# Twelve raw weight slots in the mixer instead of ten, with the mixer's tiles packed into shared memory

### What does this kernel compute?

```python
h = x @ w_in; c_q, c_kv, k_r, gate_b, gate_c, x_c = split(h)
q = rms_norm(c_q) @ w_uq;  k_nope, v = split(rms_norm(c_kv) @ w_ukv)
attn_out = causal_attention(rope(q), [k_nope, rope(k_r)], v)   # 8 heads
conv_out = gate_b * causal_dwconv(gate_c * x_c, conv_w)        # 1024 channels, 3 taps
x = layer_norm(ALPHA * x + concat(attn_out, conv_out) @ w_out)
g, u = split(causal_dwconv(x @ w_gate_up, ffn_conv_w))         # 5632 channels each
x = layer_norm(ALPHA * x + (silu(g) * u) @ w_down)
```

### What was edited?

`RAW` goes from 10 to 12 and `MORE` from 4 to 2. To make room, tiles of the mixer share memory: the attention's output `oct_` lies in `res`, `pick_r` in the tile of `cqh` and `cql`, `mask_r` in that of the cosines and sines, `krt` in `gain`, and the mixer's result `mixh`/`mixl` in `xth`/`xtl`, except the first half of the convolution, which gets tiles of its own (`conv0h`, `conv0l`). Waits, products and the order of the work stay as they are.

```diff
--- before.py
+++ after.py
@@ -67,12 +67,12 @@
 Q_MAX = max(b - a for a, b in zip(Q_CUT, Q_CUT[1:]))
 
 
-RAW = 10
-MORE = 4
+RAW = 12
+MORE = 2
 EARLY = 4
 LATE = 3
+SPLIT = 4
 WARM_LN = 10
-SPLIT = 4
 STAGE = 2048
 SPREAD_FROM = 4
 OUT_GROUPS = (2, 0, 1, 3)
@@ -199,35 +199,33 @@
         with ExitStack() as mixer_only:
             def mx_sb(name, shape, dt=F32):
                 return sb(name, shape, dt, mixer_only)
-            res = mx_sb("res", [ROWS, D_MODEL])
-            mixh = mx_sb("mixh", [P, KT, ROWS], F32R)
-            mixl = mx_sb("mixl", [P, KT, ROWS], F32R)
+            res_room = mx_sb("res", [P, D_MODEL])
+            xth = mx_sb("xth", [P, KT, XROWS], F32R)
+            xtl = mx_sb("xtl", [P, KT, XROWS], F32R)
+            conv0h = mx_sb("conv0h", [P, 4, ROWS], F32R)
+            conv0l = mx_sb("conv0l", [P, 4, ROWS], F32R)
             turned = mx_sb("turned", [P, 2, HEADS * ROPE])
             cqt = mx_sb("cqt", [P, QT, ROWS])
-            cqh = mx_sb("cqh", [P, QT, ROWS], F32R)
-            cql = mx_sb("cql", [P, QT, ROWS], F32R)
-            qrt = mx_sb("qrt", [ROPE, Q_ALL])
-            qat = mx_sb("qat", [P, KVT, Q_ALL])
-            kvg = mx_sb("kvg", [P, KV_RANK])
-            ones_row = mx_sb("ones_row", [1, P])
-            cosines, sines = (mx_sb(n, [P, GROUPS, ROPE]) for n in ("cosines", "sines"))
             pos = mx_sb("pos", [P, GROUPS], I32)
             pos_f = mx_sb("pos_f", [P, GROUPS])
             q_sq = mx_sb("q_sq", [ROWS, 3])
             kv_sq = mx_sb("kv_sq", [P, 3, TT])
             soft = mx_sb("soft", [Q_MAX, 4, BLOCKS])
-            mx_sb("mixer_rest", [P, 48])
-
-
-            oct_ = mx_sb("oct", [P, KVT, Q_ALL])
-            xth = mx_sb("xth", [P, KT, XROWS], F32R)
-            xtl = mx_sb("xtl", [P, KT, XROWS], F32R)
-            mask_r = mx_sb("mask_r", [ROWS, SEQ], F32R)
-            pick_r = mx_sb("pick_r", [ROWS, Q_ALL], F32R)
+
+
+            qrt = mx_sb("qrt", [ROPE, Q_ALL])
+            qat = mx_sb("qat", [P, KVT, Q_ALL])
+            kvg = mx_sb("kvg", [P, KV_RANK])
+            ones_row = mx_sb("ones_row", [1, P])
+            cq_split = mx_sb("cq_split", [P, 2, QT, ROWS], F32R)
+            with ExitStack() as turning:
+                cosines, sines = (sb(n, [P, GROUPS, ROPE], F32, turning) for n in ("cosines", "sines"))
+            with ExitStack() as masking:
+                mask_r = sb("mask_r", [ROWS, SEQ], F32R, masking)
+            mx_sb("turning_room", [P, 2 * GROUPS * ROPE])
             angles = mx_sb("angles", [P, 4, GROUPS, ROPE])
             ctok = mx_sb("ctok", [P, TT, KV_RANK])
             ct = mx_sb("ct", [P, KVT, SEQ])
-            krt = mx_sb("krt", [ROPE, SEQ])
             qnt = mx_sb("qnt", [P, Q_ALL])
         with ExitStack() as ffn_only:
             def ff_sb(name, shape, dt=F32):
@@ -258,6 +256,13 @@
 
 
 
+        res = res_room[0:ROWS, :]
+        oct_ = res_room[:, 0:KVT * Q_ALL].rearrange("p (r n) -> p r n", r=KVT)
+        cqh, cql = cq_split[:, 0], cq_split[:, 1]
+        pick_r = cq_split[0:ROWS].rearrange("p s k n -> p (s k n)")
+        mixh, mixl = (v[:].rearrange("p k n -> p (k n)")[:, 0:12 * ROWS].rearrange("p (k n) -> p k n", n=ROWS)
+                      for v in (xth, xtl))
+        krt = gain[0:ROPE, SEQ:2 * SEQ]
         mask_in = gain[0:ROWS, 0:SEQ]
         prob = bias[0:Q_MAX, :].rearrange("p (b n) -> p b n", n=SEQ)
         gated = cqt
@@ -396,6 +401,10 @@
 
             if k in cuts(s)[:-1]:
                 nc.tensor.wait_ge(split_lo, pieces_to(s, cuts(s).index(k)))
+
+        def conv_rows(conv0, v, half):
+
+            return v[:, 8:12, :] if half else conv0[:]
 
         def ln2_part(i):
 
@@ -518,6 +527,10 @@
             def rows_of(v, g, a=0, b=None):
                 return lambda k: v[:, 4 * g + k, a:b]
 
+            def mixed(v, conv0, g):
+
+                return rows_of(conv0, 0) if g == 2 else rows_of(v, min(g, 2))
+
             def stage_of_x(s, g, dst, a):
 
                 products(dst, s, rows_of(xth, g, a, XROWS), rows_of(xtl, g, a, XROWS), g == 0,
@@ -525,7 +538,7 @@
 
 
             pe.wait_ge(zeros_ready, 1)
-            zeros = mixh[:].rearrange("p k n -> p (k n)")[:, 0:512]
+            zeros = cq_split[:].rearrange("p s k n -> p (s k n)")[:, 0:512]
             for _ in range(WARM_FIRST):
                 pe.matmul(bank(B_ACC[0]), zeros[:, 0:P], zeros, start=True, stop=True)
 
@@ -716,14 +729,14 @@
                 if n == 0:
                     pe.wait_ge(*((conv_lo, 1), (ov_lo, 1), (ov_lo, 2), (conv_lo, 2))[i])
                 g = OUT_GROUPS[i]
-                products(bank(B_OUT[n])[0:ROWS, :], S_OUT + j, rows_of(mixh, g), rows_of(mixl, g), i == 0,
+                products(bank(B_OUT[n])[0:ROWS, :], S_OUT + j, mixed(mixh, conv0h, g), mixed(mixl, conv0l, g), i == 0,
                          i == 3).then_inc(stage_used, 1)
                 attention(24 + j)
                 if j == 1:
                     turn_b(1)
 
 
-            idle_with = mixh[:].rearrange("p k n -> p (k n)")[:, 0:512]
+            idle_with = xth[:].rearrange("p k n -> p (k n)")[:, 0:512]
             for _ in range(WARM_LN):
                 pe.matmul(bank(B_X1T[0]), idle_with[:, 0:P], idle_with, start=True, stop=True)
 
@@ -911,7 +924,7 @@
 
             def high_of_conv(half):
                 act.wait_ge(conv_full, half + 1)
-                act.copy(mixh[:, 8 + 4 * half:12 + 4 * half, :], gated[:]).then_inc(conv_hi, 1)
+                act.copy(conv_rows(conv0h, mixh, half), gated[:]).then_inc(conv_hi, 1)
 
             def mixer(j):
                 if j == 2:
@@ -1063,7 +1076,7 @@
             def after(s):
                 split_low(s + SPLIT)
 
-            dve.memset(mixh[:].rearrange("p k n -> p (k n)")[:, 0:512].bitcast(F32), 0.0).then_inc(zeros_ready, 1)
+            dve.memset(cq_split[:].rearrange("p s k n -> p (s k n)")[:, 0:512].bitcast(F32), 0.0).then_inc(zeros_ready, 1)
             dve.memset(ones_row[:], 1.0)
             dve.memset(eps[:, 0:1], LN_EPS)
             dve.memset(eps[:, 1:2], RMS_EPS).then_inc(set_up, 1)
@@ -1208,8 +1221,8 @@
 
             def low_of_conv(half):
                 dve.wait_ge(conv_hi, half + 1)
-                at = slice(8 + 4 * half, 12 + 4 * half)
-                dve.tensor_tensor(mixl[:, at, :], gated[:], mixh[:, at, :].bitcast(F32), ALU.subtract).then_inc(conv_lo, 1)
+                dve.tensor_tensor(conv_rows(conv0l, mixl, half), gated[:], conv_rows(conv0h, mixh, half).bitcast(F32),
+                                  ALU.subtract).then_inc(conv_lo, 1)
 
             def mixer(j):
                 if j == 2:
```

### Where does the old version spend its time?

The page is one execution under the profiler, slowest core; times in us unless marked ns, Lnnn a source line. Parts: engine busy times, 40 slices in busy tenths (PEclk is TensorE's granted clock), DMA queues, the critical chain, the costliest instruction groups (busy, mean ns, idle before and its releaser), DMA issues.

```text
span 615.6 us, 6568 instructions; the slowest of 8 cores (606.0 to 615.6 us)
## 1 busy us (share of the span) xinstructions
PE 566.3 (92%) x2583; PEld 359.6 (58%) x2583; DVE 514.2 (84%) x459; ACT 406.9 (66%) x332; POOL 0.2 (0%) x4
## 2 busy tenths in 40 slices
PE   8899989999999979999999999899898897888883
PEld 6885665565765645665666565555645555454452
DVE  3788977756778889999998999897888879888796
ACT  4559864654558677777767776666666666666662
POOL 0000000000000000000000000000000000000000
PEclk9999998999999999999999999999899999999998
DMA  8999999997799999999999999999999999999971
GB/s 260 317 344 341 343 334 336 341 345 259 259 293 338 348 342 349 342 323 341 345 348 345 334 324 342 347 343 343 336 324 340 342 347 340 342 338 329 350 257 34
DMA packets 29458, 198.58 MB, mean 323 GB/s; under 512 B 3435, under 2 KB 3948, under 8 KB 6066
## 3 DMA queue, kind: packets, MB, share of 16 engines
q1 hardware_dynamic: 29268, 197.91, 94.9%
q10 hardware_dynamic: 160, 0.26, 0.1%
HBM read 197.64 MB, written 0.52 MB: 322 GB/s over the span
## 4 chain that ended last, share of the span: by engine, by line
DMA 39%; PE 36%; DVE 16%; ACT 5%; issue 2%; SPq 1%; DVEq 0%; ACTq 0%
PE psum L514 25%; DMA raw<-in_w_down 22%; DVE wl L372 12%; DMA raw_more<-in_w_down 11%; DMA raw<-in_w_mix 5%; ACT wh L367 4%; PE psum L808 2%; DMA raw<-in_x_all 2%; PE psum L642 1%; PE psum L618 1%; PE psum L784 1%; DVE y L1361 1%; PE psum L602 1%; PE psum L619 1%; DVE y_tap L1358 1%
## 5 line engine op out<-in xcount | busy, mean ns | idle before, releaser
L372 DVE TENSOR_TENSOR wl<-raw,wh 128x2048 fp32r<-128x2048 f32 (+4 forms) x157 | 327.5, 2104 | 75.2 <-ACT wh L367 74.7
L367 ACT CAST wh<-raw 128x2048 fp32r<-128x2048 f32 (+4 forms) x157 | 274.1, 1760 | 132.0 <-PE psum L514 48.8
L514 PE MATMUL psum<-wh,x1h 128*66 128x512 f32 x352 | 140.2, 398 | 9.7 <-DVE wl L372 7.7
L514 PE MATMUL psum<-wl,x1h 128*66 128x512 f32 x352 | 138.5, 394 | 0.0
L514 PE MATMUL psum<-wh,x1l 128*66 128x512 f32 x352 | 138.5, 393 | 0.0
L372 DVE TENSOR_TENSOR wl<-raw_more,wh 128x2048 fp32r<-128x2048 f32 x40 | 91.1, 2288 | 12.4 <-ACT wh L367 11.9
L367 ACT CAST wh<-raw_more 128x2048 fp32r<-128x2048 f32 x40 | 75.9, 1905 | 28.6 <-DMA raw_more<-in_w_gate_up 14.2
L514 PEld LDWEIGHTS psum<-wh,x1h 128*66 128x66 f32 x352 | 48.1, 137 | 54.9 <-DVE wl L372 14.6
L808 PE MATMUL psum<-wh,acts 128*128 128x512 f32 x168 | 68.7, 409 | 4.3 <-DVE wl L372 4.3
L514 PEld LDWEIGHTS psum<-wh,x1l 128*66 128x66 f32 x352 | 47.9, 136 | 33.3
L808 PE MATMUL psum<-wl,acts 128*128 128x512 f32 x168 | 66.6, 397 | 0.0
(11 more groups left out here) (179 smaller groups left out, 473.3 us busy)
## 6 DMA issues: line engine op xcount, KB each, us to landing
raw<-in_w_gate_up SPq DMA_DIRECT2D x63, 1024.0 KB, 30.9
raw<-in_w_down SPq DMA_DIRECT2D x31, 1024.0 KB, 33.3
raw_more<-in_w_gate_up SPq DMA_DIRECT2D x25, 1024.0 KB, 32.7
raw<-in_w_mix SPq DMA_DIRECT2D x24, 1024.0 KB, 25.9
raw<-in_w_out SPq DMA_DIRECT2D x13, 1024.0 KB, 7.5
raw_more<-in_w_down SPq DMA_DIRECT2D x12, 1024.0 KB, 30.5
raw<-in_w_q SPq DMA_DIRECT2D x4, 1024.0 KB, 23.7
raw<-in_w_uq SPq DMA_DIRECT2D x3, 1024.0 KB, 25.9
```

The source lines that it names most:

```text
L367: nc.scalar.copy(wh[:, s % SPLIT, a:b], raw_of(s)[:, a:b]).then_inc(split_hi, 1)
L372: nc.vector.tensor_tensor(wl[:, s % SPLIT, a:b], raw_of(s)[:, a:b], wh[:, s % SPLIT, a:b].bitcast(F32), ALU.subtract).then_inc(split_lo, 1)
L514: ins = pe.matmul(dst, v(k), w[:, k, :], start=(first and k == 0 and q == 0), stop=(last_ and k == 3 and q == 2))
```

### What were the times without the change?

| | before |
|---|---|
| time, median of 3 (lowest to highest) | 617.12 us (616.88 to 629.33) |
| profiled execution: its time, its span | 617.37 us, 615.6 us |
| spans of the 8 cores | 606.0 to 615.6 us |
| busy: PE, DVE, ACT | 566.3, 514.2, 406.9 us |
| moved by DMA | 198.58 MB, mean 323 GB/s |
| DMA share of the chain of waits | 39% |

### What was expected?

The prediction took weight transfers, 198.58 MB per core at about 340 GB/s, to bound the kernel. It summed 617.1 - 2.9 = 614.2 us, plus half a microsecond for restarting the queue: 614.7 us, range 612.3 to 617.3.

### What happened to the run time?

Run time stayed within half a per cent, down by 0.37%.

| | before | after |
|---|---|---|
| time, median of 20 runs each (lowest to highest) | 619.73 us (615.82 to 637.99) | 616.75 us (614.05 to 635.27) |
| ratio after / before, 95% interval | | 0.9963 [0.9945, 0.9981] |
| profiled execution: its time, its span | 617.37, 615.6 us | 616.95, 615.1 us |
| busy: PE, DVE, ACT | 566.3, 514.2, 406.9 us | 568.5, 513.8, 406.6 us |

The medians hold every run and the ratio leaves the disturbed ones out. The kernel is 0.37% faster, 2.3 us (1.2 to 3.4 us by the interval) of 617. The bytes are the same and the busy times agree within 0.4%.

What follows compares the result with a forecast made beforehand.

Steps and rivals of the forecast that it cites:

- first term: At the gate before load 54: gain at most 2.9 us, load 54's 8.7 us landing less 5.8 us with the queue nearly empty.
- DMA idle time in the mixer is what counts: Mixer, dip from 154 to 185 us at 259 GB/s: idle DMA microseconds matter anywhere unless the queue empties again later.
- the gate at load 54 eats most of what twelve slots could bring: Mixer's end: two more slots would be worth some 6 us, but load 54 still waits for `ov_done`; 2.9 us at most remain.
- the queue stands empty at the gate: Ahead of load 54: with twelve slots, loads up to 53 come earlier and are all done by 173 us.
- Half a microsecond lost in restarting an empty queue: At the gate: restarting the empty queue may give back half a microsecond, moving the forecast from 614.2 to 614.7 us.
- The sum's starting term: Whole kernel: the time before the change, 617.1 us, from which the forecast gain was subtracted.
- the queue doesn't run dry later: At 225 to 240 us: loads still take 15.7 us to land, so the gain is kept to the end.
- the new layout has no price: Mixer tiles: changed views, the memset and the idle products on other tiles carry no new wait.
- The outcome that was feared: DMA-bound part: new layout or burst after the empty queue disturbs the cores' shared bandwidth by a per cent, giving 620 us.

### Why the prediction held in its mechanism and ran high in its first term

The main cause of the measured 0.37%: with twelve raw slots the last load ahead of the gate (load 53) lands 7 us earlier, measured from the end of the attention: by the median of eight cores 2.2 us ahead of it instead of 4.9 us behind it. So load 54, which the gate releases at that end, meets little or nothing in flight and lands 5.6 us after its issue instead of 7.8 us. The rest of the 7 us is lost, because load 54 still waits for `ov_done`, the end of the attention's last product: the queue's wait for it grew from 1.1 to 9.2 us, and on the profiled core the DMA engines stood idle for about 4 us ahead of it. The packing of the memory has no part in the gain that the runs could tell (0.2%): with it alone, and the old ten and four slots, the kernel took 1.0004 of the time before.

- **That DMA idle time in the mixer is what counts.** Held. The long pieces of the chain of waits, of 32 to 35 us each from 360 us on, are still weight transfers. Moving only the gate, and nothing that computes, moved the time from 1.0063 (two loads earlier) over 0.9963 (the change) to 0.9919 (two loads later) of the kernel before. Each of the two loads that were moved behind the gate cost 3.1 us, the time that 1 MB takes at 340 GB/s. The prediction misread where the dip lies: 259 GB/s are the page's slices from 138 to 169 us, and from 169 to 185 us it shows 293 GB/s. No term hung on that. The Trainium skill, "DMA: Bandwidth & Descriptors", section "Specifications", puts a core's share of HBM at about 358 GB/s; the trace's 340 GB/s from 200 to 580 us lies just under it, which fits a kernel that has no faster transfer to gain by.
- **That the gate at load 54 eats most of what twelve slots could bring (some 6 us).** Held, and shown from both sides: with the gate two loads later the kernel was 5.0 us faster than before (3.0 to 7.0), and with the gate where the change left it 2.3 us. Another measure, the span less the time to the attention's last product (median of eight cores), gives 6.4 and 2.0 us. The Trainium skill, "DMA: Bandwidth & Descriptors", section "Anatomy of one DMA — SWDGE (gpsimd) path", says that DMA engines don't wait on semaphores, the issuing sequencer does. Here, on SyncE's queue, the trace agrees: nothing was issued for 9.2 us ahead of load 54, though the slot that load 56 takes was free: with the gate two loads later, a load went into it 5.2 us before the attention ended.
- **That the queue stands empty at the gate.** Held on five of the eight cores. On the other three load 53 landed 0.8 to 2.7 us after the attention's end.
- **The sum's first term, 8.7 - 5.8 = 2.9 us.** This is the step that failed in size. It was the time from issue to landing of load 54 before, less that of a lone load, both from one core, and it measured about 2 us. On the profiled core the first was right (8.7 us), but load 54 landed in 6.9 us after the change instead of 5.8 us: 1.8 us. Over the eight cores the median went from 7.8 to 5.6 us: 2.2 us. The medians of span less attention went down by 2.0 us, the timed runs 2.3 us (1.2 to 3.4).
- **Half a microsecond lost in restarting an empty queue.** It came from no row, and it is by luck that it covered most of the first term's excess: 2.4 us were forecast in all and 2.3 us measured. On the profiled core the engines carried almost nothing for 2.1 us after load 54 was issued, but what an empty queue costs beside a busy one was not measured by itself.
- **The sum's starting term, 617.1 us.** This failed as a level. It is a median of three runs; over 20 runs each the medians came to 619.73 us before and 616.75 us after. From 619.73 us the forecast of 614.7 us is 5.0 us or 0.8% away, and the change gave 0.37%. The forecast is right as a difference from its own base, and too low as a level by 2 us.
- **That the queue doesn't run dry later.** Held for the change: 14.9 us to land at 225 to 240 us, and as much moved from 200 to 580 us as before (129.28 MB and 129.15 MB). It is no property of twelve slots: with twelve from first to last, and so without the gate at load 54, the queue ran dry at the first layer norm. That kernel stood at 0.9951, no better than the change, where the one with the gate two loads later stood at 0.9919.
- **That the new layout has no price.** Held within 0.2%: packed, but with the old ten and four slots, the kernel took 1.0004 [0.9987, 1.0021] of the time before. The outcome that was feared, 620 us by disturbed bandwidth, did not show.

A gate still later than load 56 was not tried, but the kernel with twelve slots throughout, which has no gate there, issued load 56 only 0.8 us after the attention's end, when its slot was split. So from load 56 on the slots hold the loads, and not this gate. Not settled is what the next fixed wait costs: right behind load 56 the queue waits for `b_turned`, 2.6 us in the kernel with the gate two loads later. Not settled either is the size of that kernel's gain over the change, 2.7 us by the timed runs and 4.4 us by the cores' medians.

### What carries over to other kernels?

When a ring of buffers gets deeper, look for the fixed waits in the order of loads that were placed for the old depth. One wait in an in-order queue stops everything behind it, and here moving it by two loads was worth at least as much (2.7 us by the timed runs, 4.4 us by the cores) as the memory that had been freed (2.3 and 2.0 us). Ask of each load ahead of such a gate how long before the gate its slot comes free: one that goes out 1.5 us ahead is still in flight when the gate opens. Read how much lead is left from the time between issue and landing at the next place where the consumer stands still. And size a term of few microseconds from all cores: load 54 took 7.0 to 8.7 us to land before the change, and the forecast used the 8.7 us of one core.

### What did the runs show of the hardware?

- The rate from 200 to 580 us was 340 GB/s on the profiled core both before and after; the pause at the gate left it unchanged.
- The waits at the gate repeat to 0.1 us on all eight cores (1.1 us before, 9.2 us after), though the attention's last product starts at times 8 us apart (169.4 to 177.4 us in the execution after). The transfers don't repeat like that: load 53, issued 9.5 us ahead of the gate on every core, landed in 4.8 to 12.2 us.
- Load 54 after the change, 1 MB issued with little or nothing in flight, landed 4.7 to 7.3 us after its issue on the eight cores, while the full queue moved 1 MB every 3.1 us (340 GB/s). On the profiled core nearly no bytes moved in the first 2.1 us after that issue.
